# Stick-breaking attention in row pairs of 17 key blocks, with values projected in 512 columns and transposed by DMAs

## Chip, cores and metric

The kernel runs on 8 cores of one Trainium2 chip. Each core computes two of the 16 sequences, alone; the cores exchange nothing. The metric is the device time of the slowest core in microseconds, lower is better.

## What is computed

A two-layer trunk over x of 16 x 2048 x 1024. Layer 0 has a pooling mixer and a spatial gate, layer 1 has gated linear attention (C) and stick-breaking attention (D). Each layer projects the normalized input, runs its two mixers, multiplies by SiLU of a gate and projects out in two halves. The part that matters here is D, with 8 heads of 128 channels:

```python
def stick_breaking(q, k, v):
    for i in range(S // 128):                                   # 16 query blocks of a head
        z = einsum('bthd,bshd->bhts', q[:, q0:q1], k[:, :q1]) * scale   # i+1 key blocks
        strict = arange(q1)[None, :] < arange(q0, q1)[:, None]
        log_beta = log_sigmoid(z)
        log_1m = where(strict, log_sigmoid(-z), 0.0)
        after = cumsum(log_1m, reverse=True) - log_1m
        w = where(strict, exp(log_beta + after), 0.0)
        outs.append(einsum('bhts,bshd->bthd', w, v[:, :q1]))
y = concatenate([yc, yd]) * silu(gate);  return x + gate_res * (y @ out_w)
```

## The kernel before

All engines run programs written out by hand, in order, with semaphores between them. For each of the two sequences (b) layer 1 runs GLA, then its half of the output projection (`pe_out`, h = 0), then attention (`pe_sb`, `act_sb`, `dve_sb`, `pool_sb`, `sp_sb`), then the other half (h = 1). The normalized input lies transposed in `hT`, with 2048 tokens on the free axis.

A head needs 12 pieces (`pe_piece`) and four gate pieces. A piece of q, k or gate is 8 matmuls of 512 columns (weights stationary, 512 tokens moving), and comes out with channels on partitions. A value piece is 32 matmuls of 128 columns with hT stationary, so that it comes out with tokens on partitions, as the output matmul wants it. `PIECE_SLOT` and `GATE_SLOT` say behind which row each piece of the next head (or gate of this one) stands; two banks (3 and 6) take turns. ScalarE copies q and v pieces to SBUF, VectorE the k pieces (line 1818).

The 16 rows (query blocks) of a head run from the longest, 16 key blocks, to the shortest, one (`ORD`). Per row: TensorE makes the scores z in up to four chunks of 512 keys (line 1196), and adds the mask to the diagonal block by a matmul (1199), into three banks in turn (`ZBANKS`). ScalarE writes sigmoid(-z) into one of four fp32 row buffers P (1501). VectorE scans the row backwards in place with a running product (1826). GpSimd subtracts neighbours, which gives the weights w in bf16 (707), in one of three buffers. SyncE issues a DMA transpose of w (452) into one of four buffers wT, which lie in `ow`, the tile of the output weights. TensorE multiplies v by wT (`Ost`, line 1214), three rows behind. TensorE is four rows ahead (`LEAD`) with the scores. Per four rows VectorE multiplies the output bank by the gate into yT (1834); GpSimd makes the gate product (720).

The weights come through a ring of six slots `wr`, loaded by GpSimd's queue (465); each head takes two slots, with four transfers. In the last head the buffers wT move to free ring slots, so that the output weights can be loaded into `ow` (`owload`, 474), from row 5 of that head. The first rows of the next sequence's input are loaded by SyncE between the transposes of the last head (`sp_front`). At the start of a stretch all 12 pieces of head 0 come first, then four rows of scores, then the loop over heads and rows.

Of the kernel before, what the change touches and what calls it, by code (L numbers as in the profile page):

```python
# [27 lines left out]
ORD = tuple(range(15, -1, -1))  # L28
NR = len(ORD)
LEAD = 4  # L30

GROUPS = (3, 2, 1, 0)
GROUP_SLOT = (3, 7, 11, 15)
GATE_SLOT = {1: 0, 5: 1, 9: 2, 13: 3}

PRE_BANKS = (0, 1, 4, 6, 2, 3, 5)
# [4 lines left out]
OUT_ORDER = {(0, 0): NATURAL, (0, 1): NATURAL, (1, 0): NATURAL, (1, 1): NATURAL[4:] + NATURAL[:4]}  # L41
# [15 lines left out]

CH = [chunks_of_row(i) for i in ORD]

CB = [sum(len(c) for c in CH[:k]) for k in range(NR + 1)]  # L60
NCH = CB[NR]

ZBANKS = (0, 1, 2)
NWT = 4
OLAG = 3


def piece_bank(k):

    return 6 if k % 2 == 0 else 3  # L70

K_AT = {}
QV_AT = {}
for _k in sorted(PIECE_SLOT):
    _kind, _tg = PIECE_SLOT[_k]
    if _kind == "k":
        K_AT[_tg] = len(K_AT) + 1
    else:
        QV_AT[_kind, _tg] = len(QV_AT) + 1

# [5 lines left out]
class MK:  # L86
# [22 lines left out]
    def alloc(self):  # L109
# [8 lines left out]
        self.wring = [sb("wr%d" % i, [128, 8, 256], BF16) for i in range(RING)]  # L118
# [76 lines left out]
        self.P = [cv([S + 1], F32) for _ in range(LEAD)]  # L195
# [5 lines left out]
        odd_xf += [self.sv[0].rearrange("p a b -> p (a b)").bitcast(F32), self.P[0][:, 0:D],  # L201
                   self.P[1][:, 0:D], self.P[2][:, 0:D]]
        self.xf = [even_xf, even_xf, even_xf, odd_xf]
        self.wT = [self.ow[:, 2 * n:2 * n + 2, :].rearrange("p a (c t) -> p (a c) t", t=128) for n in range(NWT)]
# [18 lines left out]
    def semaphores(self):  # L223
# [47 lines left out]
        s.p_pc = sem("pe_piece"); s.d_pc = sem("dve_piece_k"); s.a_pc = sem("act_piece_qv"); s.d_one = sem("dve_ones"); s.q_one = sem("pool_ones")  # L271
        s.p_Z = sem("pe_Z"); s.a_g = sem("act_g"); s.d_P = sem("dve_scan"); s.q_w = sem("pool_w")
        s.wTt = [sem("wT_transpose%d" % i) for i in range(NWT)]; s.p_sO = sem("pe_sbO"); s.p_sG = sem("pe_sb_gate")
# [85 lines left out]
    def sp_front(self, e, F, i):  # L359
# [4 lines left out]
        if i >= NF:  # L364
            e.wait_ge(s.p_tr, NT * F + i - NF + 1)
        elif F == 1 or F == 2:

            e.wait_ge(s.d_y, 32 * F)
        elif F == 3:

            e.wait_ge(s.p_sO, NR * (7 if i < 3 else 8))
# [8 lines left out]
    def sp_out(self, e, l, b, h):  # L380
# [7 lines left out]
        def load(m):  # L388
# [3 lines left out]
            else:  # L392
                if O > 0:
                    e.wait_ge(s.xst[k], self.n_tile(O - 1, 12 + k))
                if l == 1 and h == 1:

                    e.wait_ge(s.p_sO, NR * 8 * (b + 1))
# [25 lines left out]

    def wT_of(self, R):

        H, k = divmod(R, NR)
        b, hh = divmod(H, 8)
        if hh < 7:
            return self.wT[R % NWT]
        slot = (self.at["sqk", b, 7] - 1 - R % NWT) % RING  # L430
        return self.wring[slot][:, :, :].rearrange("p a (c t) -> p (a c) t", t=128)

    def n_wT(self, R):

        return 16 * (R // NWT + 1)

    def sp_sb(self, e, b):
# [3 lines left out]
        for hh in range(8):  # L441
            H = 8 * b + hh
            if hh == 7:

                e.wait_ge(s.p_sG, 4 * H)
            for k in range(NR):
                R = NR * H + k
                L = 128 * (ORD[k] + 1)
                e.wait_ge(s.q_w, R + 1)
                if R >= NWT:  # L450
                    e.wait_ge(s.p_sO, R - NWT + 1)
                e.dma_start_transpose(out=self.wT_of(R)[:, 0:ORD[k] + 1, :], in_=self.w[R % 3][:, 0:L]
                                      ).then_inc(s.wTt[R % NWT], 16)
                if b == 0 and hh == 7 and k in (6, 7, 8):
                    self.sp_front(e, 3, k - 6)
# [1459 lines left out]
```

## Time and profile before

| | us |
|---|---|
| median of two runs (2811.39 and 2820.57) | 2815.98 |
| the profiled execution | 2805.12 |
| its span on the slowest core | 2803.5 |

| engine | busy us | share of the span |
|---|---|---|
| TensorE (PE) | 2445.2 | 87% |
| VectorE (DVE) | 1685.7 | 60% |
| ScalarE (ACT) | 1190.1 | 42% |
| GpSimd (POOL) | 1142.8 | 41% |

The page's shares are means over the whole span, over stages with different limits. Attention takes about 31% of the span, in two stretches. An engine's busy time there says how close it is to the period of a head; the waits say which engine released which. Matmuls overlap, so the mean length of one is more than the time that it adds.

### The profile page before, as it was taken

To read this page: it belongs to the slowest core of one execution; us is meant where nothing else is said; L and a number is where in the kernel's file an instruction comes from. 1 tells how busy PE (TensorE), PEld (TensorE's weight loads), DVE (VectorE), ACT (ScalarE), POOL (GpSimd) and SP (SyncE) were. 2 spreads that over 40 slices of the span, in tenths; PEclk is the share of its full clock that TensorE was granted. 3 is DMA by queue.
4 is the path that set the end of the run, shared out by engine and by line. 5 is a ranking of instruction groups with operands and counts; after the bars stand their busy time and mean duration, and the time that the engine had idled before them with its cause. 6 is when DMAs were issued, how large, how long until landed. Compare 5 with 4: busy or idle time off the path is not lost.

```text
span 2803.5 us, 53673 instructions; the slowest of 8 cores (2783.3 to 2803.5 us)
## 1 busy us (share of the span) xinstructions
PE 2445.2 (87%) x16080; PEld 1389.7 (50%) x16080; DVE 1685.7 (60%) x2097; ACT 1190.1 (42%) x2495; POOL 1142.8 (41%) x1010
## 2 busy tenths in 40 slices
PE   4688899979889988999888989957899898998967
PEld 2443384444338444555445655633455544565643
DVE  0345662275566136355558788757555558878868
ACT  1532031343204134566325555546566505555533
POOL 2434203412400331233218788761133307878760
PEclk9799999999999998999999999979899998999989
DMA  9951844275193436231367687697431186787766
GB/s 167 191 80 16 188 143 61 38 259 110 16 234 106 68 72 229 61 54 24 76 178 114 105 115 112 93 180 230 113 54 24 21 228 95 112 107 112 109 125 218
DMA packets 511663, 325.01 MB, mean 116 GB/s; under 512 B 377864, under 2 KB 461832, under 8 KB 511390
## 3 DMA queue, kind: packets, MB, share of 16 engines
q1 hardware_dynamic: 334464, 241.33, 33.8%
q0 software_dynamic: 176928, 80.26, 24.5%
q8 instruction: 146, 2.39, 0.4%
q14 instruction: 125, 1.02, 0.2%
HBM read 263.37 MB, written 67.11 MB: 118 GB/s over the span
## 4 chain that ended last, share of the span: by engine, by line
PE 59%; DMA 15%; issue 8%; DVE 8%; ACT 6%; POOL 3%; SPq 1%; DVEq 0%; ACTq 0%; POOLq 0%
PE bank L805 18%; PE bank L1179 11%; PE bank L957 5%; PE bank L1015 4%; PE bank L1165 4%; PE bank L876 4%; PE bank L1214 4%; PE bank L1196 3%; DMA arena<-xs_scratch 3%; DMA wr<-ada_w 3%; DMA arena<-x 2%; DMA xs_scratch<-xt 2%; DMA xs_scratch<-arena 2%; PE bank L1002 1%; DVE tt L1707 1%
## 5 line engine op out<-in xcount | busy, mean ns | idle before, releaser
L1826 DVE TENSOR_TENSOR_SCAN arena<-arena,bank 128x2048 f32<-128x2048 f32 (+15 forms) x256 | 607.9, 2408 | 168.9 <-ACT arena L1501 168.4
L805 PE MATMUL bank<-hT,wr 128*128 128x512 bf16 x3072 | 696.3, 384 | 11.6 <-DMA arena<-pool_w 8.5
L957 PE MATMUL bank<-ow,yT 128*128 128x512 bf16 x2048 | 466.3, 385 | 26.6 <-DVE tt L1707 26.0
L805 PEld LDWEIGHTS bank<-hT,wr 128*128 128x128 bf16 x3072 | 302.4, 99 | 370.2 <-issue 30.8
L1179 PE MATMUL bank<-hT,wr 128*128 128x512 bf16 x1536 | 416.0, 399 | 53.4 <-DVE arena L1818 52.7
L1501 ACT ACTIVATE arena<-bank 128x512 f32<-128x512 f32 (+3 forms) x640 | 323.3, 536 | 268.6 <-POOL xt L707 87.5
L707 POOL TENSOR_TENSOR xt<-arena 128x1536 bf16<-128x1536 f32 (+15 forms) x171 | 342.1, 2002 | 139.4 <-DVE arena L1826 78.3
L957 PEld LDWEIGHTS bank<-ow,yT 128*128 128x128 bf16 x2048 | 200.7, 99 | 274.7 <-issue 58.7
L1196 PE MATMUL bank<-arena 128*128 128x512 bf16 (+3 forms) x640 | 229.0, 370 | 29.7 <-ACT arena L1501 24.0
L1179 PEld LDWEIGHTS bank<-hT,wr 128*128 128x128 bf16 x1536 | 144.7, 102 | 193.2 <-issue 85.1
L707 POOL TENSOR_TENSOR g<-arena 128x1792 bf16<-128x1792 f32 (+7 forms) x85 | 169.4, 1992 | 73.3 <-DVE arena L1826 39.1
L1707 DVE TENSOR_TENSOR tt<-bank,Gb 128x512 f32<-128x512 f32 x256 | 175.5, 686 | 23.9 <-PE bank L957 20.2
L1214 PE MATMUL bank<-ow,arena 128*128 128x128 bf16 x1904 | 178.2, 220 | 0.0
L1214 PEld LDWEIGHTS bank<-ow,arena 128*128 128x128 bf16 x1904 | 137.2, 98 | 73.5 <-issue 3.7
L1487 ACT ACTIVATE arena<-bank 128x512 bf16<-128x512 f32 x128 | 76.2, 595 | 224.5 <-PE bank L1179 157.9
L794 PE MATMUL bank<-ident_f,arena 128*128 128x128 f32 x512 | 82.5, 318 | 87.3 <-ACT hT L1322 65.0
L535 POOL TENSOR_SCALAR arena<-arena,frstd 128x1024 f32<-128x1024 f32 x64 | 72.3, 1137 | 209.0 <-ACT frstd L1311 208.9
L1692 DVE TENSOR_TENSOR tt<-bank,sg 128x512 f32<-128x512 f32 x64 | 44.3, 692 | 184.6 <-ACT sg L1377 184.6
L465 POOL DMA_DIRECT2D wr<-even_in_w x40 | 35.9, 903 | 253.6 <-PE bank L876 250.3
L608 POOL TENSOR_TENSOR yT<-tt,yT 128x512 bf16<-128x512 f32 x64 | 73.7, 1152 | 156.2 <-DVE tt L1692 156.2
L1165 PE MATMUL bank<-wr,hT 128*128 128x128 bf16 x2048 | 132.9, 219 | 0.0
L1592 DVE TENSOR_SCALAR hT<-bank,A,abT 128x128 bf16<-128x128 f32 x256 | 86.9, 404 | 73.6 <-PE bank L794 73.6
(159 smaller groups left out, 3468.3 us busy)
## 6 DMA issues: line engine op xcount, KB each, us to landing
arena<-xs_scratch SPq DMA_DIRECT2D x80, 512.0 KB, 6.1
arena<-x SPq DMA_DIRECT2D x48, 512.0 KB, 7.4
xs_scratch<-xt SPq DMA_DIRECT2D x48, 512.0 KB, 6.0
xs_scratch<-arena SPq DMA_DIRECT2D x48, 512.0 KB, 5.1
xt<-xs_scratch SPq DMA_DIRECT2D x48, 512.0 KB, 5.5
wr<-even_in_w POOLq DMA_DIRECT2D x40, 512.0 KB, 8.7
wr<-odd_in_w POOLq DMA_DIRECT2D x80, 256.0 KB, 6.3
wr<-ada_w POOLq DMA_DIRECT2D x24, 512.0 KB, 18.9
```

What stands on the lines that cost most here:

```text
L707: e.tensor_tensor(w[:, 0:L], P[:, S + 1 - L:S + 1], P[:, S - L:S], op=ALU.subtract).then_inc(s.q_w, 1)
L805: mm = e.matmul(pb[:, :], w[:, kc, :], self.hT[:, kc, tg * 512:(tg + 1) * 512], start=(kc == 0), stop=(kc == 7))
L876: mm = e.matmul(pb[:, q * 256:(q + 1) * 256], self.hT[:, kc, i * 128:(i + 1) * 128], self.wring[slot][:, kc, 0:256], start=(kc == 0), stop ...
L957: mm = e.matmul(self.banks[obanks[n % nb]][:, :], self.yT[:, j, i * 128:(i + 1) * 128], self.ow[:, j, dh * 512:(dh + 1) * 512], start=(j = ...
L1015: mm = e.matmul(banks[2][:, t2 * 256:(t2 + 1) * 256], self.hT[:, kc, i * 128:(i + 1) * 128], w[:, kc, 0:256], start=(kc == 0), stop=(kc == 7))
L1165: mm = e.matmul(pb[:, ti * 128:(ti + 1) * 128], self.hT[:, kc, i * 128:(i + 1) * 128], self.wring[sv][:, kc, 0:128], start=(kc == 0), stop ...
L1179: mm = e.matmul(pb[:, :], w[:, kc, :], self.hT[:, kc, tg * 512:(tg + 1) * 512], start=(kc == 0), stop=(kc == 7))
L1196: mm = e.matmul(pb[:, 0:w], self.sqT[p][:, i * 128:(i + 1) * 128], self.skT[p][:, k0:k0 + w], start=True, stop=(c > 0))
L1214: mm = e.matmul(o, self.sv[p][:, j, :], wT[:, j, :], start=(j == 0), stop=(j == i))
L1501: e.activation(self.P[R % LEAD][:, S - L + k0:S - L + k0 + w], banks[ZBANKS[G % 3]][:, 0:w], AF.Sigmoid, scale=-QS).then_inc(s.a_g, 1)
L1707: e.tensor_tensor(tt[:], self.banks[obanks[(2 * m + dh) % len(obanks)]][:, :], Gb[:, dh * 512:(dh + 1) * 512], op=ALU.mult).then_inc(s.d_o ...
L1826: e.tensor_tensor_scan(row, row, bass.AP(one.tensor, one.offset, [[512, 128], [0, L]]), 1.0, op0=ALU.mult, op1=ALU.mult).then_inc(s.d_P, 1)
```

## The change

- A step is now a pair of rows, 15-n and n for n = 0 to 7, with 17 key blocks in five chunks of scores. There are 64 steps per sequence (`NB`), and the loops run over them through all heads, with no separate start: six pieces of head 0 (k and the q of rows 12 to 15 and 0 to 3) come first, and the others are filled in by `FILL_HEAD0` and `FILL`, up to three per step. The output matmuls run four steps behind (`OLAG`), all of a row at once.
- Two banks of scores instead of three; three output banks instead of two. Long rows have three fp32 buffers (`PA`), short rows three of half the size (`PB`).
- A value piece is made as a key piece is (8 matmuls of 512 columns). ScalarE copies it to one of two halves of `junk_f`, and a DMA transpose from SyncE puts its four blocks into `sv`. ScalarE also copies the k pieces, which VectorE copied.
- SyncE's order in step m: transpose of the long row, transposes of the value pieces of step m+2, transpose of the short row. The transposed weights of three steps lie side by side, 17 blocks each, in `ow`, and for the last five steps in four ring slots.
- GpSimd loads the weights of two heads ahead of the stretch, and those of head hh+2 in step 4 of head hh. The output weights are loaded from the third step from the end, when the fifth from the end no longer needs `ow`.
- Output groups of a head are ready in the order rows 12-15, 0-3, 8-11, 4-7 (`GT`), and the last output tiles follow that order.

```diff
-ORD = tuple(range(15, -1, -1))
-LEAD = 4
-PIECE_SLOT = {0: ("k", 0), 2: ("k", 1), 3: ("k", 2), 4: ("k", 3), 6: ("q", 3), 7: ("q", 2), 8: ("v", 0), 10: ("v", 1),
-              11: ("v", 2), 12: ("v", 3), 14: ("q", 1), 15: ("q", 0)}
-ZBANKS = (0, 1, 2)
-NWT = 4
-OLAG = 3
+GT = (3, 0, 2, 1)
+PRE = (("k", 0), ("k", 1), ("k", 2), ("k", 3), ("q", 3), ("q", 0))
+FILL = {0: ((1, "k", 0), (1, "k", 1)), 1: ((-1, "g", 2), (1, "k", 2)), 2: ((-1, "g", 3), (1, "k", 3)),
+        3: ((1, "q", 3), (1, "q", 0)), 4: ((1, "v", 0), (1, "v", 1)), 5: ((0, "g", 0), (1, "v", 2)),
+        6: ((0, "g", 1), (1, "v", 3)), 7: ((1, "q", 2), (1, "q", 1))}
+FILL_HEAD0 = {0: ((0, "v", 0), (0, "v", 1), (0, "v", 2)), 1: ((0, "v", 3), (0, "q", 2), (0, "q", 1)),
+              2: ((1, "k", 0), (1, "k", 1), (1, "k", 2)), 3: ((1, "k", 3), (1, "q", 3), (1, "q", 0))}
+NP = 8
+NCH = 5
+NB = 64
+OLAG = 4
+ZBANKS = (0, 1)
+OBANKS = (4, 5, 2)
...
     def sp_sb(self, e, b):
...
+        for m in range(NB):
...
+            e.dma_start_transpose(out=self.wT_long(N), in_=self.w[N % 3][:, 0:128 * n]).then_inc(s.wTA[N % 3], 16)
+            if m + 2 < NB:
+                values(m + 2)
+            e.wait_ge(s.q_w, 2 * N + 2)
+            e.dma_start_transpose(out=self.wT_short(N), in_=self.w_short(N)).then_inc(s.wTB[N % 3], 16)
+            if b == 0 and m in (NB - 3, NB - 2, NB - 1):
+                self.sp_front(e, 3, m - (NB - 3))
...
     def pool_sb(self, e, b):
...
-        self.wload(e, ("sqk", b, 0)); self.wload(e, ("svg", b, 0))
+        for hh in range(2):
+            self.wload(e, ("sqk", b, hh)); self.wload(e, ("svg", b, hh))
...
+            if n == 4 and hh < 6:
+                self.wload(e, ("sqk", b, hh + 2)); self.wload(e, ("svg", b, hh + 2))
+            if m == NB - 3:
+                e.wait_ge(s.p_sO, 2 * (NB * b + NB - 5))
+                self.owload(e, self.d["odd_out_w"][1024:2048, :], 4 + 2 * b + 1)
...
+            if N >= 3:
+                e.wait_ge(s.wTA[N % 3], self.n_wT(N - 3))
+            e.tensor_tensor(w[:, 0:L], PA[:, S + 1 - L:S + 1], PA[:, S - L:S], op=ALU.subtract).then_inc(s.q_w, 1)
+            L, H = 128 * (n + 1), S // 2
+            e.wait_ge(s.d_P, 2 * N + 2)
+            if N >= 2:
+                e.wait_ge(s.wTB[(N - 2) % 3], self.n_wT(N - 2))
...
     def pe_piece(...):
-        if kind == "v":
-            for ti in range(4):
-                i = 4 * tg + ti
-                for kc in range(8):
-                    mm = e.matmul(pb[:, ti * 128:(ti + 1) * 128], self.hT[:, kc, i * 128:(i + 1) * 128],
-                                  self.wring[sv][:, kc, 0:128], start=(kc == 0), stop=(kc == 7))
...
+        for kc in range(8):
+            mm = e.matmul(pb[:, :], w[:, kc, :], self.hT[:, kc, tg * 512:(tg + 1) * 512], start=(kc == 0),
+                          stop=(kc == 7))
...
     def pe_sb(self, e, b):
...
+        for m in range(NB + OLAG):
+            N = NB * b + m
+            f = fill(m)
+            for c in range(NCH):
+                if m < NB:
+                    Z(N, c)
+                if c == 2:
+                    if m >= OLAG:
+                        Ost(N - OLAG, 0)
                 else:
+                    next(f, None)
+            for _ in f:
                 pass
+            if m >= OLAG:
+                Ost(N - OLAG, 1)
...
     def act_sb(self, e, b):
...
             if kind == "v":
-                dst = self.sv[H % 2][:, 4 * tg:4 * tg + 4, :].rearrange("p a b -> p (a b)")
+                V = 4 * H + tg
+                if V >= 2:
+                    e.wait_ge(s.vT[V % 2], 16 * (V // 2))
+                dst = self.junk_f[:, 512 * (V % 2):512 * (V % 2) + 512]
...
+        for m in range(NB + OLAG):
+            at = list(FILL_AT[m])
+            for c in range(NCH):
+                if m < NB:
+                    sig(NB * b + m, c)
+                if c in (1, 4) and at:
+                    evac(at.pop(0))
...
     def dve_out(...):
+        if l == 1 and h == 1:
+            e.wait_ge(s.d_ysb, 32 * (b + 1))
```

## Rows read from the trace of the kernel before

**Rows 1.** The page's first line: span, and the range over the cores.

```profile
span 2803.5 us, 53673 instructions; the slowest of 8 cores (2783.3 to 2803.5 us)
```

**Rows 2.** Chain of waits and timeline: begin and end of both attention stretches, pieces.

```profile
1434.49 10.36 PE bank L1179 x48
1444.85 7.15 PE bank L1165 x128
...
1460.54 15.76 DVE L1826 TENSOR_TENSOR_SCAN arena<-arena,bank 128x2048 f32<-128x2048 f32 x4 [18.35 <-ACT arena L1501]
...
1873.54 0.27 PE L1214 MATMUL bank<-wr,arena 128*128 128x128 bf16 x1 [0.98 <-DMA wr<-xt]
...
2288.25 10.36 PE bank L1179 x48
...
2725.51 0.22 PE L1214 MATMUL bank<-wr,arena 128*128 128x128 bf16 x1 [1.00 <-DMA wr<-xt]
```

**Rows 3.** Windows by head (first and fifth of six), then the six together.

```profile
1520.60:1571.20 50.60, 47.01 (x424) 29.80 (x423) 42.56 (x25) 28.18 (x57) 40.83 (x25) 0.97 0.75 114
...
1722.90:1773.20 50.30, 46.14 (x418) 29.17 (x416) 42.26 (x25) 27.93 (x56) 40.21 (x25) 0.97 0.84 111
...
sum 302.90, PE 277.81 PEld 175.48 DVE 253.64 ACT 167.83 POOL 238.14; mean PE 46.30 PEld 29.25 DVE 42.27 ACT 27.97 POOL 39.69
```

The columns of a window: start and end, length, busy us of PE, PEld, DVE, ACT and POOL with their instructions, granted clock, busy share of the DMA engines, GB/s.

**Rows 4.** Waits over four heads (1571.2 to 1773.2 us): total, times, longest.

```profile
DVE arena L1826 <- ACT arena L1501: 31.5, 12, 5.0
...
PE bank L1179 <- DVE arena L1818: 15.8, 6, 3.8
```

**Rows 5.** PE's timeline in one head, and a window without a gap.

```profile
1627.94 1.86 PE L1179 MATMUL bank<-hT,wr 128*128 128x512 bf16 x4 [3.80 <-DVE arena L1818]
...
1634.00:1672.20 38.20, 38.20 (x385) 25.96 (x384) 29.54 (x19) 23.68 (x47) 28.26 (x20) 1.00 0.74 100
```

**Rows 6.** Groups of instructions, whole run: busy us, mean ns, idle before.

```profile
L1826 DVE TENSOR_TENSOR_SCAN arena<-arena,bank 128x2048 f32<-128x2048 f32 (+15 forms) x256 | 607.9, 2408 | 168.9 <-ACT arena L1501 168.4 <-issue 0.4
L707 POOL TENSOR_TENSOR xt<-arena 128x1536 bf16<-128x1536 f32 (+15 forms) x171 | 342.1, 2002 | 139.4 <-DVE arena L1826 78.3 <-DMA ow<-xt 46.2 <-DMA wr<-xt 13.3
L1501 ACT ACTIVATE arena<-bank 128x512 f32<-128x512 f32 (+3 forms) x640 | 323.3, 536 | 268.6 <-POOL xt L707 87.5 <-PE bank L1196 81.0 <-POOL g L707 53.6
L707 POOL TENSOR_TENSOR g<-arena 128x1792 bf16<-128x1792 f32 (+7 forms) x85 | 169.4, 1992 | 73.3 <-DVE arena L1826 39.1 <-DMA ow<-g 25.0 <-DMA wr<-g 8.6
L720 POOL TENSOR_TENSOR tt<-tt,sg 128x512 f32<-128x512 f32 x64 | 81.3, 1271 | 1.8 <-ACT tt L1524 1.8
L1834 DVE TENSOR_TENSOR yT<-bank,tt 128x512 bf16<-128x512 f32 x64 | 43.1, 673 | 21.4 <-PE bank L1214 18.4 <-POOL tt L720 3.0
L1818 DVE CAST arena<-bank 128x512 bf16<-128x512 f32 x64 | 42.9, 672 | 2.9 <-PE bank L1179 2.8
```

**Rows 7.** GpSimd's timeline: the issue of a head's four weight loads.

```profile
1661.00 3.59 POOL L465 DMA_DIRECT2D wr<-odd_in_w  x4
```

**Rows 8.** DMA queues: 1674 to 1700 us, then one head (1621.9 to 1672.6).

```profile
q1 hardware_dynamic: 11415, 2.87, 63.2%
...
ow<-xt SPq DMA_TRANSPOSE x5, 3.9
...
q0 software_dynamic: 4160, 1.05, 22.6%
```

The columns of a queue: packets, MB, busy share of the 16 engines; of an issue: count, median us to landing.

**Rows 9.** Timeline at the end of the second stretch, around the output weights' load.

```profile
2691.21 1.58 POOL L474 DMA_DIRECT2D ow<-odd_out_w  x2
...
2697.40 9.24 SPq L452 DMA_TRANSPOSE wr<-g  x1
...
2707.55 2.11 POOL L707 TENSOR_TENSOR xt<-arena 128x1152 bf16<-128x1152 f32 x1 [8.71 <-DMA wr<-xt]
```

**Rows 10.** Output stage before attention: a window, and the weights' queue (1366 to 1440 us).

```profile
1416.00:1426.00 10.00, 8.74 (x41) 3.67 (x40) 6.25 (x10) 0.00 (x0) 0.00 (x0) 1.00 0.82 272
...
q0 software_dynamic: 4160, 1.05, 16.2%
```

More of the change, by code:

```diff
@@ L55, in chunks_of_row, with rows_of, chunks_of, piece_bank @@
     return [(512 * m, 128 * (i % 4 + 1) if m == top else 512) for m in range(top, -1, -1)]
-CH = [chunks_of_row(i) for i in ORD]
-CB = [sum(len(c) for c in CH[:k]) for k in range(NR + 1)]
-NCH = CB[NR]
-ZBANKS = (0, 1, 2)
-NWT = 4
-OLAG = 3
[L68 to L79, printed above, removed]
+NP = 8
[4 more added lines that the diff above has]
+OBANKS = (4, 5, 2)
+def rows_of(N):
+    return 15 - N % NP, N % NP
+def chunks_of(N):
+    long, short = rows_of(N)
+    return [(long, *c) for c in chunks_of_row(long)] + [(short, *c) for c in chunks_of_row(short)]
+def piece_bank(n):
+    return 6 if n % 2 == 0 else 3
+FILLS = []
+FILL_AT = {}
+for _m in range(NB + OLAG):
+    FILL_AT[_m] = []
+    for _dh, _kind, _tg in (FILL_HEAD0 if _m in FILL_HEAD0 else FILL).get(_m if _m in FILL_HEAD0 else _m % NP, ()):
+        _hh = _m // NP + _dh
+        if 0 <= _hh < 8:
+            FILL_AT[_m].append(len(FILLS))
+            FILLS.append((_hh, _kind, _tg))
+PIECES = (("k", 0), ("k", 1), ("k", 2), ("k", 3), ("q", 3), ("q", 0), ("v", 0), ("v", 1), ("v", 2), ("v", 3), ("q", 2),
+          ("q", 1))
 class Sems:
@@ L1218, in pe_sb, with Ost @@
-        for n, k in enumerate(sorted(PIECE_SLOT)):
+        def Ost(N, short):
+            H, n = divmod(N, NP)
+            i = rows_of(N)[short]
+            Q = 4 * H + 2 * (n // 4) + short
+            o = banks[OBANKS[Q % 3]][:, (i % 4) * 128:(i % 4 + 1) * 128]
+            wT = self.wT_short(N) if short else self.wT_long(N)
+            e.wait_ge(s.wTB[N % 3] if short else s.wTA[N % 3], self.n_wT(N))
+            for v in range(2):
+                e.wait_ge(s.vT[v], 16 * 2 * (H + 1))
+            if Q >= 3:
+                e.wait_ge(s.d_ysb, Q - 2)
+            for j in range(i + 1):
+                mm = e.matmul(o, self.sv[H % 2][:, j, :], wT[:, j, :], start=(j == 0), stop=(j == i))
+            mm.then_inc(s.p_sO, 1)
@@ L1508, in act_sb, with evac @@
[L1508 to L1526 removed]
+        def evac(n):
+            hh, kind, tg = FILLS[n]
+            if kind == "g":
+                gate(8 * b + hh, tg, banks[piece_bank(n)])
+            else:
+                piece(hh, kind, tg, banks[piece_bank(n)])
@@ L1528, in piece_at @@
+        for n in range(6):
+            piece(0, *PRE[n], banks[PRE_BANKS[n]])
+        for m in range(NB + OLAG):
[5 more added lines that the diff above has]
+                    evac(at.pop(0))
+            for n in at:
+                evac(n)
     def piece_at(self, kind, tg):
-        return sorted(PIECE_SLOT).index(next(k for k, v in PIECE_SLOT.items() if v == (kind, tg))) + 1
+        return PIECES.index((kind, tg)) + 1
```

392 lines of the change are left out of this document (159 added, 233 removed).

## Prediction

> **What bounds the kernel now.** The page's first line first: the cores agree within 1%, so one core speaks for all [rows 1]. The page's busy shares next: no engine is above 87%, so the stretches have to be read apart. The change touches only the two stick-breaking stretches. They last from 1434.5 to 1873.8 us and from 2288.3 to 2725.7 us, from the first projection matmul to the end of the last one that reads transposed weights, so 439 and 437 us [rows 2]. The windows by head show a fixed period: 302.9 us for six heads, 50.5 us each [rows 3]. In it PE is busy for 46 to 47 us, DVE for 42.3, POOL for 40, ACT for 28, and the DMA engines are busy for 0.75 to 0.84 of it.
>
> No engine fills the period, and the waits tell why [rows 4]: over four heads DVE waits 31.5 us for sigmoids (8 per head), and PE waits 15.8 us for one DVE cast of a key piece (4 per head). The rows run from 16 key blocks down to 1. In the long rows the scan is late, the next piece's cast stands behind it in DVE's order, and PE stops; right after the stop four 512-column matmuls take 1.86 us with the last one's drain, where four at full clock add 0.86 [rows 2, 5], so the engine runs at 1.2 instead of 2.4 GHz until 1634.0, for some 6 us. In the short rows it is the other way: from 1634.0 to 1672.2 us PE is busy in all 38.2 us at a granted clock of 1.00, and DVE in 29.5 [rows 5]. So each head is DVE-bound for a quarter and PE-bound for the rest.
>
> **Unit costs.** At full clock 48 matmuls of 512 columns take 10.36 us, 0.216 each, and 128 of 128 columns 7.15 us, 0.056 each [rows 2]. Scans: 607.9 us for 16 heads of 136 blocks, 38.0 per head. Subtractions on POOL: 342.1 + 169.4 = 511.5, 32.0 per head, and four gate products of 1.27. The product into yT is 0.67 us on DVE. Sigmoids 323.3/16 = 20.2 per head [rows 6].
>
> **The change, part by part.** *Pairs.* A row of 16-n blocks and one of n+1 make a step of 17 blocks, eight per head. Every step then asks the same of every engine:
> - PE: two pieces of 8 matmuls, 16 x 0.216 = 3.45; scores 17 x 0.054 = 0.92; two mask matmuls 0.11; outputs 17 x 0.056 = 0.95. Sum 5.43 us, 43.4 per head.
> - DVE: 38.0/8 = 4.75 for the scans and half a yT product, 5.1. The four casts (2.7 us per head) go to ACT.
> - POOL: 4.0 + 0.64, and four weight loads that take 3.6 us of issue once per head [rows 7]: 5.1 on average. The step with the loads takes 7.6 and the next two 5.3, some 2 us behind PE at worst. A row's buffer (now three) is wanted again 16.3 us after its first sigmoid, and sigmoids of a long row (4.2), scan (4.4) and subtraction (3.6) make 12.2, so 2 us fit.
> - ACT: 20.2 + 12 copies and 8 gate operations of 0.6 = 32 per head.
>
> *Values in 512 columns.* 128 matmuls (7.1 us) become 32 (6.9): nothing for PE. It adds four DMA transposes, 16 blocks per head beside 136. In a stretch with transposes alone the queue is busy 63.2% of 26 us for 2.87 MB, or 87.6 blocks of 32 KB: 0.187 us each [rows 8]. That is 28.4 us per head for 152 blocks, and 22.6% of 50.7 = 11.5 for weights, 40 in all of 43.4. SP issues them in order: behind the long row of step N it waits for the value pieces of step N+2, and the short row's transpose stands behind. The transposes trail by more than two steps anyway (scan and subtraction), and the output matmuls read four steps later, so this is cost at nothing, covered by that lag. If the cover goes, the next short subtraction waits (wTB), then a sigmoid, then PE.
>
> *Two score banks instead of three.* The fifth chunk's matmul needs the third's sigmoid, about 4 us into the step; with a gate (1.2 us on ACT) ahead of it the two meet within 0.2 us. I take 1 us per head for this and for all other rubbing of five queues over 90% full; the bounds are 0 and, from the DMA rival below, 5.
>
> **The sum for a stretch.** (1) PE through the first seven heads: 122 pieces x 8 x 0.216 = 210.6; scores and masks of 56 pairs x 1.03 = 57.6; outputs of 52 pairs x 0.95 = 49.2; together 317.4. Before, all 12 pieces of head 0 came ahead of the first score and DVE's first scan began 26 us into the stretch; now six come first (10.4 us) and the rest fill steps 0 to 3. (2) Start: value pieces of head 0 that wait for their transposes, one landing of 3.9 us [rows 8], and the first sigmoids, 5. (3) Slip, 7. (4) Head 7 has no next head to project, so DVE sets the pace: it is about 4 us behind, then 38.0 + 4 x 0.67 = 40.7. (5) Tail. The output weights (2 x 1 MB) are issued three pairs from the end, some 12.7 us ahead of the last scan's end. In the trace a transpose issued beside such a load was held: SP spent 9.24 us on issuing one, and the subtraction behind it ran 16 us after the load's issue [rows 9]. So transposes stop until about 3 us past the last scan, and then 40 blocks (7.6 us) with two short subtractions (1.7 and 1.9) that wait their turn follow: 15 us, between 10 and 22. Sum 317.4 + 5 + 7 + 4 + 40.7 + 15 = 389 us, so 50 and 48 us are won.
>
> **What it gives back.** Head 1's weights are now asked for ahead of the wait on the stores, and that is in the out stage before, where the DMA engines are already busy for 0.82 of a window; four such loads took 16.2% of 74 us = 12 us of the engines there [rows 10]. PE is busy for 8.74 of its 10 us, so some is hidden: 6 us per sequence, bounds 0 and 12. The new order of the last output tiles and the wait on d_ysb cost nothing while PE's own order already puts them behind the last outputs.
>
> **Forecast.** 98 - 12 = 86 to 87 us off. The profiled execution took 2805.1 us, so 2718; the median shown is 10.9 higher, so **2729 us**, 3.1% faster. A difference of 2% is 56 us, about what a measurement of this kernel can tell from none.
>
> **Rivals.**
> - *The DMA engines set the pace.* Busy 0.764 of 50.5 us on average over the first five heads of rows 3 (0.75, 0.74, 0.76, 0.73, 0.84), 38.6, and 3.0 more for the values makes 41.6. The fullest head in the trace is 0.84 [rows 3]. If they can't be packed fuller, a head takes 41.6/0.84 = 49.5, 5 more than forecast: seven heads, two sequences, +71: 2800. For it: weights and transposes run together for a fifth of the time. Against it: with 15-block transposes alone the engines stand idle between bursts, and a transpose lands 3.9 us after issue against a slack of a step or more. 0.22, with the cases between.
> - *SP's queue, slower than before.* Three steps per head have a value piece two steps on. If the pipeline runs less than two steps deep, SP stands on the copy while the finished short row waits; the short buffer is late by one landing (3.9 us), and PE pays the stop and some 3 us of half clock after it, as rows 5 show. 3 x 7 = 21 us per head and 14 heads: +290, 3020. It decides the sign from 6 us per head up (87/14). Against it is the worked lag of more than two steps: 0.10.
> - *A denser PE is granted less clock.* PE work is 317 us of each stretch; at 13/16 of the clock it takes 73 more, twice: 2729 + 146 = 2875, slower by 2.1%. Against it: 38.2 us without a gap at 1.00 with all eight cores alike [rows 5]. 0.03. The Trainium skill, TensorE: Matmul & The Clock Gate (the part on the clock gate) says that dense matmuls on three cores of a die are limited to 13/16 of the clock, the ratio used here; the trace of before disagrees with it, as it shows 1.00 in that stretch.
> - *PE gains but hands it on*: POOL's 7.6 us step pushes sigmoids and costs 3 us per head, 2771: 0.05.
>
> **Chances.** The forecast's own case has 0.60 and holds 2690 (no slip, weights free, tail 10) to 2755. Of the rest, DMA rival and its lighter forms give 0.10 to faster. Faster 0.70; same 0.18; slower 0.12. The range reaches from 2690 to 2800.
>
> **What would show it.** After: windows by head of 44 to 45 us, with granted clock 1.00; no PE wait for a cast; DVE and POOL near 93% in them; the DMA share at 0.90 or above. First scan some 16 us into the stretch instead of 26. A last head of about 41 us at DVE's pace, and one stop of PE of about 15 us while the output weights land. It is wrong if PE stops in every step (DMA in POOL's waits: the first rival; SP waiting on ACT's copy with transposes standing behind: the second), or if the granted clock falls without a stop.

## The result, and the profile after

| | before | after |
|---|---|---|
| median us of the runs measured together (10 and 11) | 2820.95 | 2747.91 |
| the profiled execution | 2805.12 | 2730.98 |
| its span on the slowest core | 2803.5 | 2729.4 |

The ratio of after to before is 0.9746, with a 95% interval from 0.9723 to 0.9769, so the change takes off 2.5%: 71.5 us of the 2815.98. Some executions of any of these kernels find one or both dies in a slower state; the medians above hold them, the ratios and the profiled executions are of the others. The forecast was 2729 with a range from 2690 to 2800; the median lies 19 us above it, in the range and on the side that was forecast.

The first lines of the page of after, beside [rows 1] and the shares in the table of before:

```profile
span 2729.4 us, 50206 instructions; the slowest of 8 cores (2702.0 to 2729.4 us)
PE 2423.2 (89%) x14544; PEld 1318.6 (48%) x14544; DVE 1650.1 (60%) x2033; ACT 1235.6 (45%) x2559; POOL 1140.9 (42%) x1014
```

The work has hardly changed: PE is busy for 22 us less, DVE for 36 less (the casts), ACT for 45 more. What changed is how much of a head PE fills. The windows by head of after, same columns as [rows 3]:

```profile
1492.20:1537.20 45.00, 43.94 (x322) 24.41 (x321) 39.42 (x21) 30.86 (x61) 38.82 (x23) 1.00 1.03 136
1537.20:1582.70 45.50, 44.21 (x322) 24.39 (x321) 40.11 (x21) 30.75 (x61) 40.05 (x25) 1.00 0.93 135
...
1719.30:1764.80 45.50, 43.98 (x321) 24.33 (x320) 40.03 (x21) 30.57 (x60) 39.87 (x25) 1.00 0.93 134
sum 272.60, PE 264.85 PEld 146.32 DVE 240.15 ACT 184.69 POOL 238.73; mean PE 44.14 PEld 24.39 DVE 40.03 ACT 30.78 POOL 39.79
```

A head takes 45.4 us (272.6/6) instead of 50.5. PE is busy for 0.97 of it, the granted clock is 1.00 in every window, and the DMA engines' share stands at 0.93 to 1.03. (The share is made of the packets' own times, so one above 1 can't be read as a measure of room left.) The waits of after over four heads (1537.2 to 1719.3 us), beside [rows 4]:

```profile
DVE arena L1855 <- ACT arena L1541: 21.2, 28, 1.5
...
POOL junk L774 <- DMA ow<-junk: 10.4, 4, 4.0
...
PE bank L1253 <- DMA arena<-junk_f: 1.5, 2, 0.8
...
PE bank L1253 <- DMA ow<-g: 1.2, 1, 1.2
...
PE bank L1253 <- DMA ow<-xt: 0.6, 1, 0.6
PE bank L1253 <- DMA ow<-junk: 0.4, 1, 0.4
```

No row in them has PE waiting for a cast. What it still waits for is transposes that have not landed, of values (`junk_f`) and of weights, 3.7 us over the four heads. DVE still waits for sigmoids, but 28 times for at most 1.5 us where it was 12 times for up to 5.0: the work comes evenly.

To see where the time went on all cores and not on one, the times between four marks were read from the timeline of each core: the first output matmul of the stage ahead (h = 0), the first projection matmul of the stretch, and the end of its last output matmul. Medians over the eight cores, us:

| | ahead of it all | output stage 0 | attention 0 | between | output stage 1 | attention 1 |
|---|---|---|---|---|---|---|
| before | 1366.7 | 60.6 | 439.9 | 349.6 | 59.4 | 435.8 |
| after | 1371.0 | 66.1 | 395.9 | 348.7 | 65.7 | 393.1 |
| difference | +4.3 | +5.5 | -44.0 | -0.9 | +6.3 | -42.7 |

The attention stretches won 86.7 us, the output stages ahead of them gave back 11.8. The first column varies by 10 us or more from core to core and run to run, in stages that no kernel here changes, so small effects are read from the other columns only.

### The profile page after: what moved, and what is told of

It is laid out like the page before. It is cut to its first block, busy times and chain, and to the rows that moved or that the text cites. A ratio compares the mean times of both kernels' runs of the same rounds, so it can differ in the third digit from the quotient of the medians.

```text
span 2729.4 us, 50206 instructions; the slowest of 8 cores (2702.0 to 2729.4 us)
## 1 busy us (share of the span) xinstructions
PE 2423.2 (89%) x14544; PEld 1318.6 (48%) x14544; DVE 1650.1 (60%) x2033; ACT 1235.6 (45%) x2559; POOL 1140.9 (42%) x1014
## 3 DMA queue, kind: packets, MB, share of 16 engines
q14 instruction: 126, 1.03, 0.1%
## 4 chain that ended last, share of the span: by engine, by line
PE 57%; DMA 18%; ACT 7%; DVE 6%; issue 6%; SPq 3%; POOL 2%; ACTq 0%; DVEq 0%; POOLq 0%
PE bank L865 19%; PE bank L1218 12%; PE bank L1017 5%; PE bank L1075 4%; PE bank L936 4%; DMA arena<-x 3%; PE bank L1235 3%; PE bank L1253 3%; DMA wr<-ada_w 3%; DMA arena<-xs_scratch 2%; DMA ow<-xt 2%; DMA xs_scratch<-arena 2%; DMA arena<-junk_f 2%; DMA xs_scratch<-xt 2%; PE bank L854 1%
## 5 line engine op out<-in xcount | busy, mean ns | idle before, releaser
L865 PE MATMUL bank<-hT,wr 128*128 128x512 bf16 x3072 | 698.0, 384 | 10.3 <-DMA arena<-pool_w 7.5
L1218 PE MATMUL bank<-hT,wr 128*128 128x512 bf16 x2048 | 522.0, 381 | 0.0
L1017 PE MATMUL bank<-ow,yT 128*128 128x512 bf16 x2048 | 479.4, 393 | 30.0 <-DVE tt L1741 30.0
L865 PEld LDWEIGHTS bank<-hT,wr 128*128 128x128 bf16 x3072 | 302.7, 99 | 370.6 <-issue 31.7
L1541 ACT ACTIVATE arena<-bank 128x512 f32<-128x512 f32 (+3 forms) x640 | 331.4, 536 | 153.7 <-PE bank L1235 85.7
L1218 PEld LDWEIGHTS bank<-hT,wr 128*128 128x128 bf16 x2048 | 190.6, 98 | 190.8 <-issue 5.1
L764 POOL TENSOR_TENSOR xt<-arena 128x2048 bf16<-128x2048 f32 (+7 forms) x86 | 245.6, 2855 | 60.0 <-DVE arena L1855 60.0
L1235 PE MATMUL bank<-arena 128*128 128x512 bf16 (+3 forms) x640 | 220.7, 347 | 17.6 <-ACT arena L1541 12.5
L1253 PE MATMUL bank<-ow,arena 128*128 128x128 bf16 x2006 | 150.4, 219 | 19.0 <-DMA arena<-junk_f 6.1
L1253 PEld LDWEIGHTS bank<-ow,arena 128*128 128x128 bf16 x2006 | 129.0, 98 | 76.5 <-issue 30.2
L854 PE MATMUL bank<-ident_f,arena 128*128 128x128 f32 x512 | 86.9, 330 | 80.4 <-ACT hT L1349 59.5
L764 POOL TENSOR_TENSOR g<-arena 128x1792 bf16<-128x1792 f32 (+7 forms) x42 | 120.0, 2858 | 15.0 <-DVE arena L1855 14.7
L1075 PE MATMUL bank<-wr,hT 128*128 128x256 bf16 x1024 | 125.8, 277 | 0.0
```

The lines of the kernel that those rows point to most:

```text
L764: e.tensor_tensor(w[:, 0:L], PA[:, S + 1 - L:S + 1], PA[:, S - L:S], op=ALU.subtract).then_inc(s.q_w, 1)
L854: mm = e.transpose(self.banks[first + c // 4][:, (c % 4) * 128:(c % 4 + 1) * 128], self.xf[F][i % NF][:, c * 128:(c + 1) * 128], self.iden ...
L865: mm = e.matmul(pb[:, :], w[:, kc, :], self.hT[:, kc, tg * 512:(tg + 1) * 512], start=(kc == 0), stop=(kc == 7))
L1017: mm = e.matmul(self.banks[obanks[n % nb]][:, :], self.yT[:, j, i * 128:(i + 1) * 128], self.ow[:, j, dh * 512:(dh + 1) * 512], start=(j = ...
L1075: mm = e.matmul(banks[2][:, t2 * 256:(t2 + 1) * 256], self.hT[:, kc, i * 128:(i + 1) * 128], w[:, kc, 0:256], start=(kc == 0), stop=(kc == 7))
L1218: mm = e.matmul(pb[:, :], w[:, kc, :], self.hT[:, kc, tg * 512:(tg + 1) * 512], start=(kc == 0), stop=(kc == 7))
```

## The experiments

All rows of the table are read from a profiled execution as above. "Ratio" is to the kernel before, with its 95% interval.

| | ratio | output 0 | attention 0 | between | output 1 | attention 1 |
|---|---|---|---|---|---|---|
| before | 1 | 60.6 | 439.9 | 349.6 | 59.4 | 435.8 |
| after | 0.9746 (0.9723 to 0.9769) | 66.1 | 395.9 | 348.7 | 65.7 | 393.1 |
| before, ScalarE copies k | 0.9784 (0.9684 to 0.9885) | 60.9 | 410.2 | 350.0 | 59.5 | 407.2 |
| after, VectorE copies k | 0.9776 (0.9695 to 0.9857) | 65.3 | 408.0 | 351.2 | 63.0 | 404.6 |
| after, head 1's weights late | 0.9679 (0.9581 to 0.9776) | 60.7 | 396.8 | 350.2 | 59.8 | 392.9 |
| after, values as before | none | 67.2 | 388.6 | 351.1 | 67.1 | 384.1 |
| after, weight loads spread | none | 67.4 | 387.4 | 347.5 | 66.3 | 384.3 |
| late and spread | 0.9592 (0.9512 to 0.9672) | 60.8 | 388.2 | 349.3 | 60.4 | 385.0 |
| late, spread, values as before | 0.9601 (0.9495 to 0.9707) | 60.7 | 389.7 | 347.1 | 59.7 | 384.7 |
| after, output weights 3 steps later | 0.9734 (0.9654 to 0.9814) | 67.6 | 395.5 | 350.6 | 66.3 | 394.2 |
| late, spread, output weights last | 0.9688 (0.9670 to 0.9707) | 60.6 | 377.5 | 363.9 | 61.0 | 377.5 |

Two rows have no ratio, and many of the intervals overlap, so the rows are told apart by their stages. Where nothing was changed the rows agree within 2 to 3 us, which is the error to read the table with; both stretches and both stages together tell more than one.

### What is the pairs' share, and what is the moved cast's?

The forecast costed four casts on DVE as 2.7 us of its work, and took PE's stop as a thing that the pairs remove. Two kernels separate them. The first is the kernel before with nothing changed but the engine of the k copies.

```diff
 # act_sb, piece(): no longer skips k
-                dst = self.sqT[H % 2][:, tg * 512:(tg + 1) * 512]
-            e.activation(dst, pb[:, :], AF.Copy).then_inc(s.a_pc, 1)
+                dst = (self.sqT if kind == "q" else self.skT)[H % 2][:, tg * 512:(tg + 1) * 512]
+            e.activation(dst, pb[:, :], AF.Copy).then_inc(s.d_pc if kind == "k" else s.a_pc, 1)
 # dve_sb: the kpiece() calls are gone
```

> The kernel before with one part of the change: ScalarE copies the key pieces instead of VectorE; rows, order and values as before. Theory (the cast behind a scan stops TensorE, but in the long rows VectorE is the bound, so what is won is the casts' own time there): the stop of 3.8 us goes, VectorE loses 2.7 us per head, a head goes from 50.5 to 48, ratio to before 0.985 to 0.99 (35 us faster); the pairing keeps the rest. Rival (the stop and the half clock after it are the whole loss, 7 us per head, whatever the row lengths): a head goes to 44 to 45 us, ratio 0.97 or less, and the pairs are worth nothing. Second rival (ScalarE's copies hold the sigmoids of long rows): 50.5 or more.

Measured: attention 410.2 and 407.2, so 29.7 and 28.6 us less per stretch, 58 in all. The windows by head of this kernel, core 4:

```profile
1549.20:1596.10 46.90, 44.53 (x418) 28.59 (x417) 39.79 (x20) 29.70 (x61) 39.96 (x25) 1.00 0.78 119
1596.10:1642.90 46.80, 44.51 (x417) 28.59 (x416) 39.79 (x20) 29.67 (x61) 39.91 (x25) 1.00 0.77 119
```

A head has fallen from 50.5 to 46.8 us with the uneven rows still in place, and the granted clock is 1.00; before it was 0.97 in the two windows of [rows 3] and 0.95 over the four heads of [rows 4]. The stop of PE and the half clock behind it are gone. The long rows still make DVE wait, and PE now waits for sigmoids, 2 us a head (rows over four heads, 1549.2 to 1735.4 us):

```profile
DVE arena L1825 <- ACT arena L1501: 25.5, 8, 5.0
ACT arena L1501 <- POOL xt L707: 18.4, 19, 1.9
...
PE bank L1196 <- ACT arena L1501: 8.1, 7, 1.7
```

The gain lies between the two that were expected: more than the casts' own time (35 us in all, a head of 48), less than a head of 44 to 45.

The second is the reverse: the changed kernel with the k copies back on VectorE, the first of a step ahead of the long row's scan, the second behind it.

```diff
 # dve_sb of the changed kernel, ahead of each scan
+                for k in (at[0:1] if short == 0 else at[1:]):
+                    if FILLS[k][1] == "k":
+                        kpiece(FILLS[k][0], FILLS[k][2], banks[piece_bank(k)])
 # act_sb skips the k pieces; the waits on a k copy go by d_pc
```

> The changed kernel with one part undone: VectorE copies the key pieces again, the first of a step ahead of the long row's scan, the second behind it. The run before showed that this copy alone, moved to ScalarE in the kernel before, takes 58 us of the 87 that the two attention stretches got shorter. Theory (the copy behind a scan stops TensorE with any order of rows, and pairs only add 14 us per stretch): stops of 1 to 4 us come back in the steps with key pieces, a head grows from 45.5 to 48 or more, 30 to 60 us slower in all than the changed kernel. Rival (pairs have evened the load, so that VectorE with 42.8 us of work in 45.5 takes the copies in its stride): a head stays below 46.5, at most 14 us slower.

Measured: attention 408.0 and 404.6, 12.1 and 11.5 us more than after; a head takes 46.4 to 48.0 us. Two of its windows (core 6) and two rows of the waits over four heads (1565 to 1752 us; the casts are line 1882 in this kernel):

```profile
1613.00:1659.80 46.80, 44.06 (x315) 24.38 (x320) 42.46 (x25) 28.76 (x56) 39.88 (x25) 1.00 0.88 127
...
1706.20:1754.20 48.00, 44.43 (x317) 24.58 (x322) 42.51 (x25) 28.96 (x57) 42.04 (x26) 1.00 0.91 130
```

```profile
DVE arena L1866 <- ACT arena L1542: 17.9, 26, 1.1
...
PE bank L1218 <- DVE arena L1882: 6.1, 12, 0.9
```

PE waits for a cast again, but 0.9 us at most, and its granted clock is 1.00 in these windows. DVE waits too, in 26 short waits, so it builds up no lag like the one that made a cast 3.8 us late. The loss of 23.6 us in all is again between the two expected, 30 to 60 and at most 14. The four kernels together, both stretches added: the cast alone is worth 58.3 us (29.7 + 28.6), the pairs and all the rest of the change without it 63.1 (31.9 + 31.2), both 86.7. So 35 us (58.3 + 63.1 - 86.7) are the same gain had twice: either edit takes away the stop of PE. One moved copy brings two thirds of what the attention stretches won, and, as it gives nothing back in the output stages, more than three quarters of the net gain of 74.9 us (86.7 - 11.8).

### Why is a head 45.4 us and not 44.4?

The chain of waits of after, in the part of one head where the weights are loaded, shows what holds PE there (start, length, what):

```profile
1673.62 1.18 SPq L479
...
1674.88 1.19 SPq L498
...
1676.22 10.76 DMA ow<-g
...
1687.44 0.89 PE bank L1253 x13
```

SP issues the transpose of a value piece, then that of the short row, then that of the long row behind it, and this last one lands 10.8 us after its issue; the output matmuls that want it come four steps later and yet are late. Beside it in the timeline:

```profile
1673.72 3.58 POOL L510 DMA_DIRECT2D wr<-odd_in_w  x4
...
1676.22 3.14 SPq L494 DMA_TRANSPOSE ow<-g  x1
...
1683.69 4.63 SPq L494 DMA_TRANSPOSE ow<-xt  x1
...
1687.44 0.89 PE L1253 MATMUL bank<-ow,arena 128*128 128x128 bf16 x13 [1.22 <-DMA ow<-g]
```

Four loads of 256 KB were issued just ahead, and SP itself needed 3.1 and 4.6 us to issue transposes that mostly take it 1.2 to 1.6. Two causes were possible: the value transposes (the queue has more to do than it can), or the four loads at once. Each was taken away.

```diff
 # values as before: 32 matmuls of 128 columns, copied straight to sv, no value transposes
+        if kind == "v":
+            for ti in range(4):
...
+                for kc in range(8):
+                    mm = e.matmul(pb[:, ti * 128:(ti + 1) * 128], self.hT[:, kc, i * 128:(i + 1) * 128],
+                                  self.wring[sv][:, kc, 0:128], start=(kc == 0), stop=(kc == 7))
```

> The changed kernel with one part undone: values are projected as before (32 matmuls of 128 columns, tokens on partitions) and copied straight into sv, with no value transposes. In the changed kernel a head takes 45.5 us, while its matmuls sum to 43.4, and the DMA engines are busy for 0.93 to 1.03 of it. Theory (transposes that land late cost the other 2 us): 16 blocks fewer per head take 3 us off the DMA engines, a head goes to 44 us, both stretches get 8 to 12 us shorter, in all 16 to 24 us faster than the changed kernel, a ratio to before near 0.967. Rival A (the two score banks, or ScalarE, cost the 2 us): a head stays at 45.5 to 45.7, no gain, ratio 0.974 to 0.976. Rival B (the values in 512 columns are worth something to TensorE beyond the 0.2 us per head that I worked out): a head grows to 46.5 or more, ratio 0.980.

```diff
 # weight loads spread: q and k in step 4, value and gate in step 7
-                self.wload(e, ("sqk", b, hh + 2)); self.wload(e, ("svg", b, hh + 2))
+                self.wload(e, ("sqk", b, hh + 2))
+            if n == 7 and hh < 6:
+                self.wload(e, ("svg", b, hh + 2))
```

> The changed kernel with the four weight loads of a head split: those of q and k in step 4, those of v and gate in step 7. Theory (late transposes behind a pile of weight loads, landing up to 10 us after issue, hold the output matmuls): the pile is halved, the longest landing falls to 6 us or less, a head goes from 45.5 to 44.5, 14 us faster in all. Rival (the DMA engines are short of throughput as a whole, not at one place): a head stays within 0.3 us of 45.5, since the bytes are the same.

Measured: with the values as before attention falls by 7.3 and 9.0 us, with the loads spread by 8.5 and 8.8. In both a head takes about 44.5 us. Either one is enough: PE stands still for transposes only where both meet. The landings themselves did not become as short as was expected for the spread loads (6 us or less): in the first stretch the longest, from issue to landing, is 8.4 us there, 10.2 with the values as before and 10.8 in after. Whether taking both away brings more is asked below.

### The output stage, and a version that beats both

The four loads for head 1 were put back behind the stores of the output stage, and the rest left:

```diff
-        for hh in range(2):
-            self.wload(e, ("sqk", b, hh)); self.wload(e, ("svg", b, hh))
+        self.wload(e, ("sqk", b, 0)); self.wload(e, ("svg", b, 0))
...
 # behind the waits on the stores and the memsets
+        self.wload(e, ("sqk", b, 1)); self.wload(e, ("svg", b, 1))
```

> The changed kernel with the weights of head 1 asked for only after the stores of the output stage have landed, as before; head 0's as in both kernels. In the traces the output stage before attention grew from 60 to 66 us in both sequences. Theory (the four early loads share the DMA engines with the stage's own transfers): the stage goes back to 60 us, and nothing is lost in attention, since head 1's weights are first read in step 2: 10 to 12 us faster than the changed kernel. Rival (the stage is longer for another cause, such as cores that differ): it stays at 66 us and the time is the same within 2 us.

Measured: the output stages are back at 60.7 and 59.8 us (5.4 and 5.9 less than after) and attention stays within 1 us. So the early loads cost 11.3 us and gained nothing; head 1's weights are in time without them.

Then the late and the spread loads in one kernel (the two diffs together), and the same with the values as before (all three):

> The changed kernel with values kept as it has them (512 columns, DMA transposes), head 1's weights asked for after the stores, and the loads split over steps 4 and 7. Each alone took 11 us off the output stages and 17 us off attention. Theory (they act at different places, so they add): 28 us faster than the changed kernel, ratio to before 0.965; beside the run with the values undone as well it says what the values part is worth once transposes are no longer late: within 5 us of it. Rival (the split works only because head 1's loads were early): attention goes back to 392 or more.

> The changed kernel with all three edits: values projected and copied as before, head 1's weights asked for after the stores, and the loads of each head split over steps 4 and 7. Theory (values and the pile of loads both act through late transposes, and the floor is TensorE's 43.4 us per head): attention 384 and 380 us (from 396 and 393), the output stages 60 us: 30 to 36 us faster than the changed kernel, ratio to before 0.962. Rival (each edit alone has removed all that there was): attention stays at 388 and 384, ratio 0.966.

Measured: 0.9592 (0.9512 to 0.9672) and 0.9601 (0.9495 to 0.9707), lowest times 2707.0 and 2706.8 us. In the stages they agree within 2.2 us, and attention stands where either edit alone had brought it (388.2 and 385.0, 389.7 and 384.7), not at the 384 and 380 expected if the two added up: so once the loads are spread, the values' transposes cost nothing, and their new form gains nothing either. The windows by head with late and spread loads, core 6:

```profile
1548.70:1593.00 44.30, 43.68 (x315) 24.48 (x320) 40.10 (x21) 30.74 (x60) 39.60 (x25) 1.00 0.93 136
1593.00:1637.30 44.30, 43.68 (x315) 24.47 (x320) 40.10 (x21) 30.84 (x60) 40.48 (x25) 1.00 1.01 140
```

Over four heads from there (1548.7 to 1725.9 us) the waits have one row left in which PE waits:

```profile
PE bank L1237 <- issue: 0.7, 4, 0.2
```

And the chain of waits between 1600 and 1700 us, by line, in this kernel and then in after:

```profile
by line: PE bank L1220 61.9%; PE bank L1255 17.1%; PE bank L1237 16.8%; PE bank L1240 2.9%; issue 1.5%
```

```profile
by line: PE bank L1218 43.6%; PE bank L1253 13.3%; PE bank L1235 12.2%; DMA ow<-g 10.8%; DMA ow<-xt 10.1%; issue 2.6%; SPq L498 2.4%; SPq L479 2.4%; PE bank L1238 1.3%; ACT junk_f L1517 1.2%; ACTq L1506 0.0%; ACTq L1510 0.0%; SPq L478 0.0%;
```

This shows the cause: in after a fifth of the chain (10.8 + 10.1%) is transposes in flight, with the loads spread it is PE from end to end, though the DMA engines are no less busy (0.93 to 1.01).

### The tail

From the end of the last scan (1824.1 us on core 7) to the end of the last output matmul (1843.2), after needs 19.0 us. In the kernel before the same step took 9.1 us (core 3, 1864.7 to 1873.8); in the second stretch it is 15.4 for 7.7. The rows of the timeline that carry it:

```profile
1814.64 1.58 POOL L519 DMA_DIRECT2D ow<-odd_out_w  x2 [2.15 <-PE bank L1253]
...
1820.13 5.53 SPq L494 DMA_TRANSPOSE wr<-xt  x1
...
1821.83 2.28 DVE L1855 TENSOR_TENSOR_SCAN arena<-arena,bank 128x1024 f32<-128x1024 f32 x1
...
1830.68 1.97 PE L1253 MATMUL bank<-wr,arena 128*128 128x128 bf16 x17 [4.51 <-DMA wr<-xt]
...
1840.57 1.12 PE L1253 MATMUL bank<-wr,arena 128*128 128x128 bf16 x9 [3.27 <-DMA wr<-xt]
...
1842.14 1.01 PE L1253 MATMUL bank<-wr,arena 128*128 128x128 bf16 x8 [0.45 <-issue]
```

To see what the load of the output weights costs here, it was moved behind the last subtraction:

```diff
-            if m == NB - 3:
+            if m == NB:
                 e.wait_ge(s.p_sO, 2 * (NB * b + NB - 5))
                 self.owload(e, self.d["odd_out_w"][1024:2048, :], 4 + 2 * b + 1)
```

> The changed kernel with the output weights loaded only after the last subtraction, not three pairs from the end. In the changed kernel they are issued at 1814.6 us, the last scan ends at 1824.0, the last output matmul on transposed weights at 1843.2, and the output stage begins at 1852.2. Theory (the load holds the transposes, so the tail after the last scan is 19 us where 9 would do): the last output matmul comes 9 to 10 us earlier in both sequences. But the load now starts 10 us later and takes 15 us, and the output stage needs it, so the stage begins 0 to 7 us earlier in the first sequence and 0 in the second: 0 to 7 us in all. Rival (the tail is held by the chain of scan, subtraction and transpose alone): the tail stays at 19 us, and the output stage begins up to 10 us later, twice, some 15 us slower.

Measured: nothing gained (395.5 and 394.2 for 395.9 and 393.1), where 9 to 10 us a stretch were expected. The step from the last scan to the last output matmul takes 16 to 23 us on the eight cores (first stretch), 17 to 20 in after; so it stays as long as the rival said, but not for the rival's reason. The transposes ahead of the load are now issued in 1.2 to 1.8 us, and the last one meets it (core 0, where the last scan ends at 1830.0):

```profile
1832.41 1.57 POOL L519 DMA_DIRECT2D ow<-odd_out_w  x2
1832.58 2.70 SPq L498 DMA_TRANSPOSE wr<-junk  x1
...
1836.87 0.66 PE L1252 MATMUL bank<-wr,arena 128*128 128x128 bf16 x9 [1.73 <-DMA wr<-xt]
...
1851.62 1.01 PE L1252 MATMUL bank<-wr,arena 128*128 128x128 bf16 x8 [14.08 <-DMA wr<-junk]
```

One transpose of eight blocks keeps PE waiting for 14.1 us; its matmuls start 16.3 us after its issue is done (1832.58 + 2.70 to 1851.62). So the load was moved once more, behind the landing of the last transposes, in the version with late and spread loads:

```diff
-            if m == NB - 3:
-                e.wait_ge(s.p_sO, 2 * (NB * b + NB - 5))
-                self.owload(e, self.d["odd_out_w"][1024:2048, :], 4 + 2 * b + 1)
...
 # behind the loop over the steps
+        N = NB * b + NB - 1
+        e.wait_ge(s.wTA[N % 3], self.n_wT(N))
+        e.wait_ge(s.wTB[N % 3], self.n_wT(N))
+        self.owload(e, self.d["odd_out_w"][1024:2048, :], 4 + 2 * b + 1)
```

> The version with the values' transposes, head 1's weights loaded late and the weight loads of a head spread, and in it the output weights of the second half are asked for only when the last transposes of the stretch have landed. In the version with the load three steps from the end, 18.7 us pass between the end of the last scan and the last output matmul (core 6, first stretch), and 27 to 28 to the next stage's first output matmul. Theory A (the load holds the transposes; the tail's own work is the last long subtraction 2.1 us, the last short one 1.9, two issues of 1.3 and one landing of about 5): the tail falls from 18.7 to 9 to 12 us, the load's 2 MB land 10 to 14 us later than that, and the next stage begins 20 to 26 us after the last scan instead of 27 to 28, so the whole gains 0 to 15 us and the stage table moves time from attention to the stretch behind it. Theory B (the tail is the transposes' own amount of work): the tail stays at 17 to 19 us, the load comes on top of it, and the kernel loses 15 to 25 us. A moved load without any effect on the tail and no loss is expected by neither.

Measured, core 4 (the last scan ends at 1803.2):

```profile
1809.87 0.66 PE L1255 MATMUL bank<-wr,arena 128*128 128x128 bf16 x9 [1.58 <-DMA wr<-xt]
1810.95 0.61 PE L1255 MATMUL bank<-wr,arena 128*128 128x128 bf16 x8 [0.42 <-issue]
...
1839.08 1.49 PE L1019 MATMUL bank<-ow,yT 128*128 128x512 bf16 x3 [18.03 <-DMA ow<-odd_out_w]
```

The tail is 8.3 us instead of 18.7, less than the 9 to 12 expected and about what the kernel before needed, and attention takes 377.5 us in both stretches (10.7 and 7.5 less than with the load three steps from the end). So the load's company was worth more than half of the tail. But the next stage then stands for its weights: its first matmul starts 28 us after their issue (1810.9 to 1839.1), where 10 to 14 us were expected. The next stage's four weight loads and the next tokens' tiles are under way beside them; that they are the reason was not tested. The part between the stretches grows by 14.6 us (349.3 to 363.9), and what follows the second stretch, which the table leaves out, by 16.7 (77.7 to 94.4). The step from the last scan to the next stage's first matmul is 35.9 us, where 20 to 26 were expected. The sum is a loss of 13 us by these parts, and a ratio of 0.9688 for 0.9592, with intervals that just meet; a gain of 0 to 15 us was expected. The best of the versions is the one with late and spread loads and the output weights where the change put them; with the values as before it is the same.

## Why the prediction was right, and where it missed

The direction, the range and the mechanism of pairs that ask the same of every engine held; three of its terms were missed (the slip, the start and the tail), and so was what the casts bring.

**The pace of PE: right.** Forecast: a head bound by PE at 43.4 us, each step asking the same of every engine. With the loads spread, windows of 44.3 us with PE busy for 43.7 show it.

**The transposes "cost at nothing, covered by that lag": the step that failed.** The landing was taken from a stretch with transposes alone [rows 8], 3.9 us. Beside four weight loads it was 10.8 us, and SP's issue took 3.1 to 4.6 us, and the cover of four steps didn't hold once per head. It made the slip 2.0 us a head (45.4 - 43.4) instead of 1; spread, it is 0.9 (44.3 - 43.4), about the 1 us that the forecast took for the second score bank and all other rubbing. The reason that it named, a chunk's matmul waiting for the sigmoid two chunks back, does not show there: the one row of PE's waits above is of another kind, 0.7 us in four heads. So that 1 us was right by its size and not by its reason.

**The sum, term by term**, core 7, first stretch, from the first piece at 1448.53:

| | forecast | measured |
|---|---|---|
| first scan after | 16 | 15.2 |
| head 7's first scan after (PE 317.4, start 5, slip 7, lag 4) | 333.4 | 336.1 |
| head 7 at DVE's pace | 40.7 | 39.5 |
| tail | 15 | 19.0 |
| stretch | 389 | 394.6 |

Slip and start together were 2.7 us too low, and that hides two misses of opposite sign: the slip was 7 us more than forecast, the start some 4 less (DVE's lag behind PE's first scores of head 7 was 4.0 us, as forecast). That they nearly cancel is luck. The tail was 4 us more, inside its bounds of 10 to 22; the mechanism named for it (a transpose issued beside the output weights' load is held) is what the two tail experiments show, but the one stop of about 15 us that was forecast is here three stops for transposes, of 4.5, 1.1 (the row at 1836, not copied) and 3.3 us. The two stretches lost 44.0 and 42.7 us by the medians of the cores, where 50 and 48 were forecast: 11.3 us of the 19 that the median lies above the forecast.

**The give-back: right.** 6 + 6 us forecast, 5.5 + 6.3 measured, and 11.3 had back by the late loads. It was also avoidable. The window of after in that stage shows a share of 1.23 of the DMA engines, where [rows 10] had 0.82:

```profile
1418.00:1428.00 10.00, 7.59 (x35) 3.31 (x34) 5.17 (x8) 0.00 (x0) 0.00 (x0) 0.97 1.23 292
```

**The rest** of the 19 us is the first column of the stage table (+4.3, no part of the change) and the step from a profiled execution to the median: 10.9 us were added for it by the runs of before, and after it was 16.9 (2747.9 - 2731.0).

**What the casts are worth: mis-attributed, without harm to the sum.** The forecast gave the casts 2.7 us of DVE's work per head. They alone bring 58.3 us of 86.7, because PE's stop and its half clock hang on them. It also read each head as DVE-bound for a quarter; with the casts moved and the rows as uneven as before, a head is 3.7 us shorter, so of the 6.2 us between 50.5 and 44.3 less than half needed the pairs. The forecast came near the total, since pairs and cast remove the same stop; for either edit alone it had no price.

**The rivals.** *DMA engines set the pace*: refuted in its form. They are not limited to 0.84 of a head: 1.01 was read in a head of 44.3 us with nothing waiting for a DMA in the chain. What is true of it is that their bursts collide; that costs 1.1 us a head, not 5. The Trainium skill, DMA: Bandwidth & Descriptors (section Issuing engines are not separate DMA queues), says that transfers started by different engines end up on the same 16 DMA engines and interleave; the trace agrees, as SP's transpose beside GpSimd's four loads landed after 10.8 us, for 3.9 alone. *SP's queue*: SP waits for ACT's value copies for 11.2 us over four heads, 2.8 a head and at most 1.9 at a time, and no short buffer stops PE for it: refuted at the price given. *A denser PE is granted less clock*: refuted. PE was busy for 0.97 of six heads at 1.00 in after, and for 43.7 of 44.3 us at 1.00 with the loads spread; over the same stretch of after the other cores have 0.99 or 1.00. The 13/16 that the Trainium skill, TensorE: Matmul & The Clock Gate (the part on the clock gate), states for dense matmuls on three cores of a die does not agree with these windows, in which all eight cores run the same program. *POOL's step with the loads*: its four loads do take 3.6 us, and spreading them brings 8.5 us a stretch; but the values-as-before kernel, in which POOL's step is unchanged, gains about the same (7.3 and 9.0), so it is not POOL's time that was missing.

## What to carry to other kernels

Where a chain has one long stop, price each edit that could end it by itself: two edits that end the same stop share their gain, and the small one may bring most of it (here one copy moved to an engine with room, 58 of 87 us). A landing time read in a quiet stretch does not hold beside bulk loads: put a prefetch's pieces far apart, or in stretches with slack, before changing the transfers that suffer from it. And a load that has company has a price wherever it stands: moved out of the tail it gave 8 to 11 us a stretch and took 15 to 17 in the stage behind.

## What was not expected of the hardware

- Beside plain loads the transposes suffer twice: SP's own issue goes from mostly 1.2 to 1.6 us to 3.1 and 4.6 (5.5 beside the output weights), and the landing from about 4 us to 10.8; with one of eight blocks that met 2 MB of loads, the matmuls that read it began 16.3 us after its issue had ended.
- The busy share of the DMA engines, near 1.0, doesn't tell whether they set the pace: 0.93 to 1.03 was read with a fifth of the chain in transposes, and 0.93 to 1.01 with none.
- Stops of PE of up to 0.9 us, twelve in four heads, left the granted clock at 1.00; stops of up to 3.8 us, one or two per head, had it at 0.97 in [rows 3], with a stretch at 1.2 GHz behind the one in [rows 5] (granted clock 0.52 from 1628 to 1634 us).
